# Two-layer token mixer on eight cores: a stage of loads dropped, and loads and first operations of three stages issued one stage earlier

**Trace summary.** One profiled execution on the slowest core, in us unless ns is written; L12 is line 12 of the kernel. 1 busy time (PEld: TensorE's weight loads), 2 busy tenths in 40 slices (PEclk: granted clock), 3 DMA queues, 4 the chain that ended last, 5 costly groups with the idle time before them and its releaser, 6 DMA issues. The chain is left out here.

```text
span 3244.2 us, 55974 instructions; the slowest of 8 cores (3204.4 to 3244.2 us)
## 1 busy us (share of the span) xinstructions
PE 2800.3 (86%) x22564; PEld 2371.3 (73%) x22564; DVE 1917.2 (59%) x3915; ACT 1034.7 (32%) x1891; POOL 1039.1 (32%) x780
## 2 busy tenths in 40 slices
PE   5997999766998786999999999986997997546997
PEld 3896888653898776989888888973896886342443
DVE  4633554546398994777777777776523545345333
ACT  2333443221343352333333333332424432101111
POOL 2331001123666782333333333326331012004331
PEclk8998999768899898999999999996777997667998
DMA  6620000120454368999999999956610001236997
GB/s 206 241 92 20 3 3 3 35 98 13 151 157 143 143 234 283 305 302 303 298 312 298 305 304 300 301 191 241 234 53 20 3 3 35 97 118 215 338 337 269
DMA packets 178712, 568.30 MB, mean 175 GB/s; under 512 B 16406, under 2 KB 88214, under 8 KB 154136
## 3 DMA queue, kind: packets, MB, share of 16 engines
q1 hardware_dynamic: 128344, 336.12, 32.5%
q0 software_dynamic: 49536, 226.51, 19.9%
q10 hardware_dynamic: 576, 2.10, 0.2%
HBM read 527.94 MB, written 36.73 MB: 174 GB/s over the span
## 5 line engine op out<-in xcount | busy, mean ns | idle before, releaser
L2584 PE MATMUL PS<-hh,uh 128*128 128x384 f32 x768 | 260.1, 339 | 8.2 <-DVE ul L2669 8.1
L2738 POOL DMA_INDIRECT x_ring<-pu,x_index x128 | 164.6, 1286 | 308.8 <-DVE x_dot L2765 289.6
L2595 PE MATMUL PS<-vh,wh 128*128 128x512 f32 x768 | 239.1, 392 | 27.8 <-DVE wl L2696 27.8
L2584 PE MATMUL PS<-hh,ul 128*128 128x384 f32 x768 | 259.5, 338 | 0.0
L2584 PE MATMUL PS<-hl,uh 128*128 128x384 f32 x768 | 259.2, 337 | 0.0
L2738 POOL DMA_INDIRECT x_ring<-pv,x_index x128 | 151.9, 1187 | 318.2 <-DVE ffn L2771 281.2
L2676 DVE TENSOR_TENSOR vl<-v,vh 128x1024 fp32r<-128x1024 f32 x128 | 156.9, 1226 | 149.2 <-ACT vh L2621 135.2
L2595 PE MATMUL PS<-vh,wl 128*128 128x512 f32 x768 | 238.1, 391 | 0.0
L2595 PE MATMUL PS<-vl,wh 128*128 128x512 f32 x768 | 238.0, 391 | 0.0
L2846 DVE CUSTOM_DVE_ANT_0 x_ring<-x_ring,PS 128x1024 f32<-128x1024 f32 x88 | 107.5, 1222 | 164.8 <-DMA x_ring<-puv,x_index 162.2
L597 POOL TENSOR_TENSOR w_lo<-w_raw,w_hi 128x1024 fp32r<-128x1024 f32 (+2 forms) x44 | 132.1, 3003 | 217.3 <-ACT w_hi L668 217.3
(11 more groups left out here) (519 smaller groups left out, 7198.5 us busy)
## 6 DMA issues: line engine op xcount, KB each, us to landing
v<-pv SPq DMA_DIRECT2D x32, 2048.0 KB
u<-ut SPq DMA_DIRECT2D x96, 512.0 KB, 5.2
wts<-v SPq DMA_DIRECT2D x12, 2048.0 KB, 6.7
g<-wts SPq DMA_DIRECT2D x32, 768.0 KB
rows<-w_mod SPq DMA_DIRECT2D x22, 1024.0 KB, 6.9
w_raw<-w_ch SPq DMA_DIRECT2D x36, 512.0 KB, 4.7
wm<-w_mod SPq DMA_DIRECT2D x18, 1024.0 KB, 7.9
s_raw<-wq SPq DMA_DIRECT2D x32, 512.0 KB, 3.6
```

What stands on the lines that cost most here:

```text
L2584: mm = pe.matmul(PS[:, 6 + h % 2, 0:TD], wt[:, h % 2, k, :], x[:, k, 0:TD], start=(n == 0), stop=(n == 3 * KC - 1))
L2595: mm = pe.matmul(PS[:, 2 * o + c, :], wt[:, t % 2, toks], x[:, t % 2, c * 512:(c + 1) * 512], start=(t == 0 and n == 0), stop=(t == P - 1 ...
L2738: pool.indirect_dma_start(W["ring"][:, b, :], None, D["pu" if n < P else "pv"], where).then_inc(W["row_loaded"][b], 16)
```

**Timings so far.**

| what | value |
|---|---|
| time, median of 3 runs | 3243.31 us (3241.49 to 3251.97) |
| profiled execution, its own time | 3245.96 us |
| its span, slowest core (core 3) | 3244.2 us |
| spans of the 8 cores | 3204.4 to 3244.2 us |
| mean granted TensorE clock | 0.905 on core 3, 0.911 to 0.918 on the others |
| busy: PE, PEld, DVE, ACT, POOL | 2800.3, 2371.3, 1917.2, 1034.7, 1039.1 us |
| scan, first layer: first product to last state | 261.8 to 579.6 us |
| `linear`, first layer: first to last instruction | 581.1 to 682.7 us |
| `mix_out`, first layer: first instruction | 684.2 us |

**Task.**

```python
def token_mixers(h, p, st, rows):
    proj = einsum('btd,dc->btc', h, p['w_in'])            # one wide projection
    ret_p, rwkv_p, ml_p = split_cols(proj, ...)
    # retention: linear attention with a fixed decay per head, both directions
    log_gamma = -exp(p['ret_decay'])
    out_ret = silu(g) * head_norm(y_f + flip(y_b), p['ret_gn'])
    # rwkv7: scan with removal (S = S*w + (-S kk) b^T + v k^T), both directions
    bonus = sum(rh * k * p['rwkv_rk'], -1) * vh
    gate = sigmoid(g_low) @ p['rwkv_g_up']
    out_rwkv = (head_norm(ys[0] + ys[1], p['rwkv_gn']) + bonus) * gate
    # mLSTM: gated linear attention with running maxima, both directions
    out_ml = sigmoid(o) * head_norm(h_f + flip(h_b), p['mlstm_gn'])
    return concat([out_ret, out_rwkv, out_ml]) @ p['w_out'], new_states

def trunk_layer(x, cond, p, st, rows):
    mix, new_st = token_mixers(h, p, st, rows)
    x = layer_norm(ALPHA * x + g1 * mix, p['ln1'])
    ...                                                   # sparse feed-forward part, ln2
```

**Change tried.** The scan's own load stage goes; its loads, its two first DVE operations and its memsets now stand at the head of the scan's block, with the waits on them at the first use. The constants that `linear` used to load, and its retention decays (16 small DVE operations and three ACT exponentials), move into the scan. The small weights that `mix_out` used to load, its products of r, k and their weight on POOL, and its two gates on ACT move into `linear`. In `mix_out`, the order of the first operations changes too: PE makes `heads(0)` ahead of the spread of `gcol`, and ACT does the square and the root of tile 0 ahead of its two copies out of PSUM. The load of `m_wo` (4 MB) stays in `mix_out`, now first in its queue.

```diff
@@ rwkv: the load stage goes
-        with Phase(nc, "loaded zeroed rest_ready") as ph:
-            with nc.Block() as block:
...
-                    for to, given in loads:
-                        sp.dma_start(to, given).then_inc(ph.sem("loaded"), 16)
-                    sp.wait_ge(ph.sem("loaded"), 16 * len(loads))
...
-            ph.meet()
+        later = [(L["cum"][:], D["c_cum"]), (L["negm"][:], D["c_negm"]), (L["dist"][:], D["c_dist"]), (L["pos"][:], D["c_pos"]), (L["rdec"][:], row_bc(D["ret_decay"], layer)),
+                 (L["first"][:], D["s_la"][layer]), (L["m0"][:].rearrange("p d h -> p (d h)"), row_bc(D["s_m"], layer))]
@@ rwkv_scan
+            @block.sync
+            def _(sp):
+                for to, given in loads:
+                    sp.dma_start(to, given).then_inc(ph.sem("loaded"), 16)
+                for to, given in later:
+                    sp.dma_start(to, given).then_inc(ph.sem("later_loaded"), 16)
...
+                pe.wait_ge(ph.sem("loaded"), 16 * len(loads))
+                pe.wait_ge(ph.sem("one_ready"), 1)
+                pe.wait_ge(ph.sem("low_ready"), 1)
                 for d in range(2):
                     z_round(0, d)
...
+                act.wait_ge(ph.sem("later_loaded"), 16 * len(later))
+                act.activation(L["rdec"][:], L["rdec"][:], ACT.Exp).then_inc(ph.sem("lg_ready"), 1)
                 for u in range(N):
...
+                act.wait_ge(ph.sem("dist_ready"), 1)
+                for part in (L["fret"], L["wret"]):
+                    act.activation(part[:], part[:], ACT.Exp).then_inc(ph.sem("w_ready"), 1)
                 for d in range(2):
                     keep_solution(N - 1, d)
...
+                def decays(i):
+                    d, h = i // 4, i % 4
+                    lg = L["rdec"][:, i:i + 1]
+                    ch.inc(dve.tensor_scalar(L["fret"][:, d, :, h], L["pos"][:, d, :], lg, None, ALU.mult))
+                    ch.inc(dve.scalar_tensor_tensor(L["wret"][:, d, h, :], L["dist"][:, d, :], lg, L["negm"][:, d, :], ALU.mult, ALU.add))
...
                     for d in range(2):
                         merge(u, d, 2)
+                    if u == 0:
+                        dve.wait_ge(ph.sem("lg_ready"), 1)
+                        ch(dve.tensor_scalar(L["rdec"][:], L["rdec"][:], -1.0, None, ALU.mult))
+                    for i in range(u, 8, N):
+                        decays(i)
                     ch.sync()
@@ linear
+        loads = [(M["gup"][:], D["g_up"][layer]), (M["gn"][:], row_bc(D["gn"], layer)), (M["ln"][:], row_bc(D["ln1"], layer)), (M["hsel"][:], D["c_hsel"])]
...
+                def gated_keys(i):
+                    at = slice(tile_cols(i), tile_cols(i) + P)
+                    pool.tensor_tensor(M["rk"][:, i], chan[:, 0:4, at], chan[:, 4:8, at], ALU.mult).then_inc(S("rk_step"), 1)
+                    pool.wait_ge(S("rk_step"), i + 1)
+                    pool.tensor_tensor(M["rk"][:, i], M["rk"][:, i], bc(B["prm"][:, 30:34], 2, P), ALU.mult).then_inc(S("rk_ready"), 1)
...
                     if u + 2 < U:
                         rows(u + 2)
+                    if u < nt:
+                        gated_keys(u)
                     pool.wait_ge(S("num_ready"), u + 1)
...
-                pe.wait_ge(S("loaded"), 16 * len(loads))
                 for d in range(2):
                     logs = gates[:, span(d), 8 * d + 4:8 * d + 8]
...
-                act.wait_ge(S("loaded"), 16 * len(loads))
-                act.activation(rdec[:], rdec[:], ACT.Exp).then_inc(S("lg_ready"), 1)
+                act.activation(M["sil"][:], tokm[:, 0:nt, 768:1024], ACT.Silu).then_inc(S("sil_ready"), 1)
+                act.activation(M["og"][:], tokm[:, 0:nt, ML_O:ML_O + 256], ACT.Sigmoid).then_inc(S("og_ready"), 1)
                 keep_qk(0)
-                act.wait_ge(S("dist_ready"), 1)
-                act.activation(fret[:], fret[:], ACT.Exp).then_inc(S("w_ready"), 1)
-                act.activation(wret[:], wret[:], ACT.Exp).then_inc(S("w_ready"), 1)
...
-                dve.wait_ge(S("lg_ready"), 1)
-                ch(dve.tensor_scalar(rdec[:], rdec[:], -1.0, None, ALU.mult))
-                for d in range(2):
-                    for h in range(4):
-                        lg = rdec[:, 4 * d + h:4 * d + h + 1]
-                        ch.inc(dve.tensor_scalar(fret[:, d, :, h], pos[:, d, :], lg, None, ALU.mult))
-                        ch.inc(dve.scalar_tensor_tensor(wret[:, d, h, :], dist[:, d, :], lg, negm[:, d, :], ALU.mult, ALU.add))
-                ch.sync()
@@ mix_out
-                for to, given in loads:
-                    sp.dma_start(to, given).then_inc(S("w_loaded"), 16)
                 sp.dma_start(W["wo"][:], D["w_out"][layer].rearrange("(k p) n -> p k n", p=P)).then_inc(S("wo_loaded"), 16)
...
-                act.activation(W["sil"][:], tokm[:, 0:nt, 768:1024], ACT.Silu).then_inc(S("sil_ready"), 1)
-                act.activation(W["og"][:], tokm[:, 0:nt, ML_O:ML_O + 256], ACT.Sigmoid).then_inc(S("og_ready"), 1)
+                heads_root(0)
                 act.wait_ge(S("gb_made"), 1)
...
                 if own:
                     act.wait_ge(S("selected"), 1)
                     act.activation(before, PS[:, 4:6, :].rearrange("p b n -> p (b n)"), ACT.Copy).then_inc(S("picked"), 1)
-                first(0)
+                keep_turned(0)
...
+                heads(0)
                 for k in range(KC):
                     mm = pe.matmul(PS[:, 4 + k // 4, (k % 4) * P:(k % 4 + 1) * P], gcol[:, 0, k:k + 1].to_broadcast([P, P]), ident[:], start=True, stop=True)
                 mm.then_inc(S("gb_made"), 1)
-                pe.wait_ge(S("w_loaded"), 16 * len(loads))
-                heads(0)
                 pe.wait_ge(S("gbs_ready"), 1)
...
-                dve.wait_ge(S("w_loaded"), 16 * len(loads))
                 first(0)
```

More of the change, by code:

```diff
@@ L177, in build @@
                 B["la_hist"], B["m_hist"] = mb("la_hist", [P, NT, 2, 4, HD + 1]), mb("m_hist", [P, NT, 2, 4])
-                rwkv(nc, D, layer, B, keep, PS, ident, ones, rows)
-                linear(nc, D, layer, B, keep, PS, ident, ones, rows)
-                mix_out(nc, D, layer, B, rows, gcol, PS, ident, ones, sel if last else None)
+                L = {n: mb("l_" + n, shape) for n, shape in (("cum", [P, 2, P]), ("negm", [P, 2, P]), ("dist", [P, 2, P]), ("pos", [P, 2, 3]), ("rdec", [P, 8]),
+                                                             ("first", [P, 2, 4, HD + 1]), ("m0", [P, 2, 4]), ("wret", [P, 2, 4, P]), ("fret", [P, 2, 3, 4]))}
+                rwkv(nc, D, layer, B, L, keep, PS, ident, ones, rows)
+                nt = OWN_TILES if last else NT
+                M = {n: mb("m_" + n, shape) for n, shape in (("gup", [P, 512]), ("gn", [P, 2, D_MODEL]), ("ln", [P, 2, D_MODEL]), ("hsel", [P, 2]),
+                                                             ("rk", [P, nt, 4, P]), ("sil", [P, nt, 256]), ("og", [P, nt, 256]))}
+                linear(nc, D, layer, B, L, M, nt, keep, PS, ident, ones, rows)
+                mix_out(nc, D, layer, B, M, rows, gcol, PS, ident, ones, sel if last else None)
             with ExitStack() as ex:
@@ L850, in side_rounds, with rwkv @@
     return {r: i for i, r in enumerate(order)}
-def rwkv(nc, D, layer, B, keep, PS, ident, ones, spare):
+def rwkv(nc, D, layer, B, L, keep, PS, ident, ones, spare):
     with ExitStack() as ctx:
@@ L867, in rwkv, with rwkv_scan @@
                  (W["lora"][HD:P], D["lora"][layer][HD:P]), (W["up"][0:HD], D["lora"][layer][0:HD]), (W["up"][HD:HD + 1], D["w0"][layer]), (W["state"][:], D["s_rwkv"][layer])]
-        with Phase(nc, "loaded zeroed rest_ready") as ph:
-            with nc.Block() as block:
-                @block.sync
-                def _(sp):
-                    for to, given in loads:
-                        sp.dma_start(to, given).then_inc(ph.sem("loaded"), 16)
-                    sp.wait_ge(ph.sem("loaded"), 16 * len(loads))
[L876 to L889, removed]
-            ph.meet()
-        rwkv_scan(nc, B, W, PS, ident, ones, keep, scan_units(layer), OWN_TILES if layer == DEPTH - 1 else NT)
-def rwkv_scan(nc, B, W, PS, ident, ones, keep, units, out_tiles):
+        later = [(L["cum"][:], D["c_cum"]), (L["negm"][:], D["c_negm"]), (L["dist"][:], D["c_dist"]), (L["pos"][:], D["c_pos"]), (L["rdec"][:], row_bc(D["ret_decay"], layer)),
+                 (L["first"][:], D["s_la"][layer]), (L["m0"][:].rearrange("p d h -> p (d h)"), row_bc(D["s_m"], layer))]
+        rwkv_scan(nc, B, W, L, loads, later, PS, ident, ones, keep, scan_units(layer), OWN_TILES if layer == DEPTH - 1 else NT)
+def rwkv_scan(nc, B, W, L, loads, later, PS, ident, ones, keep, units, out_tiles):
     chan, prm, kkn, Y, hist, state = B["chan"], B["prm"], B["kkn"], B["Y"], B["rwkv_hist"], W["state"]
@@ L901, in rwkv_scan @@
              "merge_ready zt_turned merge_act zt_ready merge_dve zs_kept side_made side_kept state_added state_done")
```

(83 more changed lines are left out.)

**Forecast.** No engine was taken as full; barriers and waits for loads at stage starts bound the kernel. Gains of 3.4 + 12.8 + 11.7 + 17 = 45 us, less 1 and 1, left 43: 3200 us, between 3190 and 3213.

**Effect.** Change in run time: -0.97%.

The kernel takes 3215.2 us after the change, against 3243.31 us before. The ratio is 0.9903, with a 95% interval from 0.9878 to 0.9927: faster by 24 to 40 us.

A forecast was written before the change was run, and what follows sets the result against it.

The forecast's parts named there:

- linear's 12.8 us: Start of linear, both layers: 6.4 us per layer, from constants already there (4.32 us) and an earlier first mask (2.1 us).
- 11.7 us for the first layer: Start of mix_out, first layer: DVE's first reduction, held by the small loads from 684.19 to 695.91, gains 11.7 us.
- 17 us for the second: Start of mix_out, second layer: some 9 us of waiting inside the stage, plus 8 us from ACT doing the square first.
- The fear that the 4 MB of output weights would come too late: mix_out, first layer: output weights, needed 11.7 us earlier, perhaps late by some us; 1 us counted against the gain.
- what is moved out of such a start is gained whole, as long as it fits under the stage ahead: Stage starts at a barrier, waiting for loads issued only then: work moved out is gained whole; 45 us in all.
- The scan was to gain 1.7 us per layer: Scan's start: one barrier goes and ACT's table load falls under the wait for loads, about 1.7 us per layer.
- The small decay operations in the scan's units: End of each scan unit: small decay operations, mostly in DVE's idle time; 1 us counted against the gain.

**Why the prediction was nearly right in size, and wrong about linear and the scan.**

The forecast was 3200 us with a range of 3190 to 3213; measured were 3215.2 us, 28 us less than before and not 43. The direction was right. The median lies 2 us outside the range; the ratio of 0.9903, taken on the time before, gives 3212 us, just inside it. That it lies inside at all is the width of the range and some luck: linear's 12.8 us did not come, and mix_out gave 2 us more than was counted.

**Main cause of the gain: mix_out no longer begins with a wait for small loads.** This step said 11.7 us for the first layer and 17 us for the second, of which 8 us for the square and root that ACT now does ahead of its copies. The stage got 13.3 and 17.8 us shorter. With the four small loads put back alone, the kernel took 1.0017 of the time before, against 0.9933 on the same chip for the kernel after with only two waits at the scan's start moved; mix_out was 11.5 and 9.2 us longer, and DVE's first reduction again came 9.5 and 9.2 us after the stage's start, not 0.04. For the second layer the forecast took the wait inside the stage as some 9 us; on the core it was read from it is 8.4. The fear that the 4 MB of output weights would come too late was counted with 1 us: PE went from other products straight to the first one with them, at 704.30, 17.6 us after their load was issued; the two such loads landed 16.0 and 17.1 us after their issue, so they were in time, by half a microsecond at the least. That is close: in three other profiled executions in which this load was also the stage's first, one core's PE waited 0.35 to 0.66 us for it.

**The step that failed: "what is moved out of such a start is gained whole, as long as it fits under the stage ahead".** linear was to get 6.4 us shorter per layer. Its start did: the first masked scores came 25.3 us after its start in place of 31.4, and 21.4 in place of 26.9 in the second layer. But the stage took 100.3 us against 98.7, and 80.1 against 80.7. POOL's products of r, k and their weight had been moved into its loop. They fit into POOL's idle time, and they were weighed only as POOL's time, not as something that stops DVE. While one of them ran, a DVE operation with both operands in SBUF did not get through: on 4 elements it took 1.20 us in place of 0.16, on 256 elements 1.14 us in place of 0.43, and both stand in the chain of each unit. That is 1.75 us in each of six units, 10.5 us. With the products left out, linear took 93.1 and 74.0 us; with all of them made ahead of the loop, 91.6 and 73.5 us. That is 14.3 us less than before the change, so the forecast for linear's start holds once the products stand elsewhere; the whole kernel then took 0.9894 and, in a second comparison, 0.9870 of the time before. A DVE addition with one operand in PSUM took 0.69 us alone and under a product, and so did a reduction of one operand in SBUF. The Trainium skill, on the page "SBUF — State Buffer", section "SBUF: two separate sides", describes this as an exclusive lock on a pair of ports that DVE and GpSimd share, taken among others by a DVE operation with two SBUF inputs against a GpSimd operation that reads SBUF, and held for the whole instruction. The trace agrees, with the end of DVE's stretched operation 0.01 us behind the end of POOL's product.

The two stages got 15.3 us shorter when the products were made early, 4.8 us more than the DVE operations account for. The granted clock of TensorE fits the rest. From 40 to 60 us after the start of linear in the second layer it was 1.00 (2.4 GHz) on all eight cores before the change, with the products left out, and in both executions with them early. In all four profiled executions with the products in the loop it was 0.83 to 0.95 on every core. One core with the products in the loop, and one with them early:

```profile
2688.00:2708.00 20.00, 16.63 (x164) 15.23 (x164) 11.93 (x25) 5.95 (x14) 7.26 (x10) 0.83 0.01 2
```

```profile
2695.00:2715.00 20.00, 17.90 (x226) 16.12 (x225) 13.07 (x32) 6.92 (x15) 7.49 (x12) 1.00 0.01 2
```

(Stretch, length, busy us and instructions of PE, PEld, DVE, ACT and POOL, granted clock, share of DMA, GB/s.) Up to 30 us both cores went alike, with the first masked scores at 21.4 us. Then the first took 84.9 us for the stage and the second 75.7, 9.2 us less, of which the stretched DVE operations are 3.5. The products in the loop bring the clock down, as nothing else was changed. That they do so through the gaps that the stretched chain leaves on TensorE is likely, but no run changed the clock by itself.

The level of the clock also splits the cores: in the kernel after, linear of the second layer took 75.3 us on four cores and 84.9 us on the four others. This split is older than the products. From 20 to 30 us after the stage's start the slower four were at the lower level, 1.2 GHz, throughout, and the others at a mean of 0.70; the first product began at 32 us or later. With the products early, cores that began in these two ways took 75.7 and 71.4 us. So the products widen the split from 4 to 10 us; what makes it stays open.

**The scan was to gain 1.7 us per layer and lost 0.4 to 0.5 at its start.** The barrier that went gave 0.6 us. ACT's table load, which was to fall under the wait for the loads, came out from under it: the load stood at the head of the block before the change, and with a second wait ahead of the first activation it waited for PE's first product. The second group of products came 3.04 us behind the first and not 1.97. With that wait put behind the first activations it came after 2.00 us, though the whole kernel was not measurably faster (0.9933 of the time before). The prediction took the position of a table load for granted. The load takes 1.28 us in the trace, which agrees with the 1283 ns that the Trainium skill gives on "ScalarE: Activation LUTs", section "What ACT_TABLE_LOAD costs".

**The small decay operations in the scan's units cost next to nothing, as said.** From the scan's first cumulative product to its end the kernel took 313.3 us before and 314.0 after in the first layer. In the second layer that stretch differs by 7 us between the cores of the kernel before and tells nothing; from the last cumulative product on it took 56.6 and 56.8 us. Counted was 1 us.

The sum of the parts as measured: 31.1 us from mix_out, less 1.0 us in linear and 3.4 us in the scan, leaves 26.7 us, which fits the 28 us of the medians and the 24.9 us of the mean span of the cores. Of the scan's 3.4 us only the 1 us at its start is traced to the edit. The rest may lie between cores and executions: the second layer's scan takes 247 to 254 us from core to core in the kernel before.

**What to carry to other kernels.**

Issue a stage's small loads one stage early: a barrier followed by loads costs their whole landing time, here 9 to 11 us a layer in mix_out. Before you move work to an idle POOL, look at what DVE does in that time: here operations with both operands in SBUF were stopped until POOL's instruction had run, those with an operand in PSUM or with a single one in SBUF were not, so the place of the work matters more than its length. After an edit of waits on ACT, look where the table load stands in the trace.

**What was not expected of the hardware.**

A POOL product of 1.28 us stretches a DVE operation of 0.16 us to 1.20 us, although POOL itself is busy for only 33% of the span. A table load can wait for a semaphore as an activation does: at the scan's start it began at 269.14, 1.31 us behind PE's first product, having idled for 11.15 us in which it could have run. And one and the same stage, with the same work on all cores, took either 75.3 or 84.9 us, with the level of TensorE's granted clock that a core fell into.
